# Moving a vector job one step earlier, splitting weight units between tiles, and a weight split on GpSimd

## The edit

In the first stage, parts 0 to 2 of the second vector job run before the products of tile 1 and part 3 before those of tile 2 (before: 0 and 1, then 2, then 3, before tiles 1, 2 and 3), and the turn comes before the products of tile 3 instead of tile 4. The weight units are no longer split in pairs ahead of the norm: VectorE splits unit 0 behind the scaling of tile 0, unit 1 behind that of tile 2, unit 2 after the second job and unit 3 behind the scaling of tile 5; the low part of tile 0 follows unit 0 at once. ScalarE's high parts of units 0 and 1 move apart in the same way, and one wait of VectorE goes. In the sparse attention, ScalarE takes the high parts of four units one a step (steps 2 to 5) instead of together in step 6, and GpSimd takes the low parts instead of VectorE in step 7.

```diff
--- before.py
+++ after.py
@@ -670,6 +670,14 @@
             e.tt(WLO[:, o:o + UNIT], src, WHI[:, o:o + UNIT], ALU.subtract).then_inc(
                 *did("w_lo", ("lo", u)))
 
+    def lo_units_pool(g, units):
+        for u in units:
+            c, col, _, _ = F.units[u]
+            o = (u % UNITS) * UNIT
+            g.wait_ge(*at("hi", u))
+            src = ring[:, (c % RING) * SLOT + col:(c % RING) * SLOT + col + UNIT]
+            g.tt(WLO[:, o:o + UNIT], src, WHI[:, o:o + UNIT], ALU.subtract).then_inc(*did("w_lo_pool", ("lo", u)))
+
     def split_of(p, o=0):
         return WHI[:, p.at:p.at + p.cn], WLO[:, p.at:p.at + p.cn]
 
@@ -901,11 +909,14 @@
             if k < n["tiles"]:
                 for s in segs:
                     scale_dve(v, c, k, s)
-            if n["split"] and k >= 1 and by_dve(c, k - 1):
+            if n["split"] and k >= 1 and by_dve(c, k - 1) and (c or k > 1):
                 for s in segs:
                     low_dve(v, c, k - 1, s)
             if between:
                 between(k)
+            if (c, k) == (0, 0):
+                for s in segs:
+                    low_dve(v, c, 0, s)
 
     def apply_act(a, c, between=None):
         n = NORM[c]
@@ -1635,9 +1646,9 @@
     def gqa_pe(pe):
         st, steps = L["gqa_in"], L["ada0"]
         def second_job(k):
-            for s in {1: (0, 1), 2: (2,), 3: (3,)}.get(k, ()):
+            for s in {1: (0, 1, 2), 2: (3,)}.get(k, ()):
                 ada_part_pe(pe, L["ada_pe"][4 + s], 1, s)
-            if k == 4:
+            if k == 3:
                 ada_turn_pe(pe, 1)
                 give(bank_of["rs", 0])
 
@@ -3223,10 +3234,10 @@
 
     def nsa_act(a):
         for i in range(11):
-            if i == 6:
-                hi_units(a, L["o_out"].first)
             if 1 <= i < 8:
                 nsa_exp_act(a, i)
+            if 2 <= i < 6:
+                hi_units(a, L["o_out"].first[i - 2:i - 1])
             if 2 <= i < 10:
                 nsa_copy(a, i - 2, 1)
             if i >= 4 and i % 2 == 0:
@@ -3234,8 +3245,6 @@
 
     def nsa_dve(v):
         for i in range(1, 10):
-            if i == 7:
-                lo_units(v, L["o_out"].first)
             if i < 8:
                 nsa_max_dve(v, i)
             if 2 <= i <= 8:
@@ -3244,6 +3253,7 @@
                 nsa_copy(v, i - 2, 0)
 
     def nsa_pool(g):
+        lo_units_pool(g, L["o_out"].first)
         for f in range(4):
             g.wait_ge(*at("oh", f))
             g.tt(HLO[:, f, 0:256], h[:, f, 0:256], HHI[:, f, 0:256], ALU.subtract).then_inc(
@@ -3770,9 +3780,11 @@
         first_squares_act(a)
         root_act(a, 0)
         ada_row_act(a, 0, None)
-        hi_units(a, L["gqa_in"].first[0:2])
+        hi_units(a, L["gqa_in"].first[0:1])
 
         def second_job(k):
+            if k == 1:
+                hi_units(a, L["gqa_in"].first[1:2])
             if k == 3:
                 ada_row_act(a, 1, 0)
                 hi_units(a, L["gqa_in"].first[2:4])
@@ -3832,12 +3844,14 @@
         ada_job_dve(v, 0)
 
         def second_job(k):
+            if k in (0, 2):
+                lo_units(v, L["gqa_in"].first[k // 2:k // 2 + 1])
             if k == 3:
-                v.wait_ge(*at("mod0", 0, 0))
                 ada_job_dve(v, 1)
-                lo_units(v, L["gqa_in"].first[2:4])
+                lo_units(v, L["gqa_in"].first[2:3])
                 v.wait_ge(*at("mod", 0, 1))
-        lo_units(v, L["gqa_in"].first[0:2])
+            if k == 5:
+                lo_units(v, L["gqa_in"].first[3:4])
         apply_dve(v, 0, [("mod", 0, 0)], second_job)
         gqa_dve(v)
```

## The program it belongs to

```python
def norm_modulate(h, g, shift, scale):
    return rms_norm(h, g) * (1 + scale) + shift

def first_block(...):
    silu_c, silu_cc = jax.nn.silu(c), jax.nn.silu(c_ctx)
    ...
        sh1, sc1, g1, sh2, sc2, g2 = (a[:, None, :] for a in jnp.split(silu_c @ ada_w[i] + ada_b[i], 6, axis=-1))
        hx = norm_modulate(x, norm1_g[i], sh1, sc1)
        hc = norm_modulate(ctx, norm1_g[i], csh1, csc1)
        ox, oc = gqa_mixer(hx, hc, gqa_w_in[j], ...)       # q, k, v = split(h @ w_in), for x and ctx
    ...

def second_block(...):
    ...
            yc = _nsa(q, kc, vc, ks, vs, kw, vw, gl, ...)  # softmax attention over compressed, selected and windowed keys
            yd = _short_conv(bg, cg, hd, conv_w[i])
            h = h + jnp.concatenate([yc, yd], axis=-1) @ o_w_out[i]
    ...
```

## Baseline

| what | value |
|---|---|
| median of three runs | 2070.64 us (2067.16 to 2074.06) |
| profiled execution, its own time | 2077.58 us |
| its span in the trace | 2075.7 us |
| TensorE busy | 1947.7 us, 94% |
| VectorE busy | 1334.4 us, 64% |
| ScalarE busy | 1073.5 us, 52% |
| GpSimd busy | 280.0 us, 13% |
| chain that ended last | PE 82%, DVE 8%, ACT 4%, issue 3%, POOL 2%, DMA 1% |
| mean granted clock | 0.965 |

### One profiled run, no edit

How to read it: one execution, slowest core, us unless ns; L and a number is a source line. 1 busy time by engine, 2 the same in 40 slices (tenths; PEclk the granted TensorE clock), 3 DMA queues, 4 the chain that set the end, 5 groups by cost and what they waited for, 6 DMA issues and landing times.

```text
span 2075.7 us, 32710 instructions
## 1 busy us (share of the span) xinstructions
PE 1947.7 (94%) x13400; PEld 1659.5 (80%) x13400; DVE 1334.4 (64%) x2036; ACT 1073.5 (52%) x1744; POOL 280.0 (13%) x291
## 2 busy tenths in 40 slices
PE   6999889999999899899999889999988899999998
PEld 3675568888787785899998888999877688888886
DVE  2338545676545558677667556545666688888886
ACT  2346533333334466466555425444445577676774
POOL 1201123010100300332111412111101000000000
PEclk9999999999999899999999999999998999999998
DMA  8332443554222220245553113555542489889794
GB/s 320 127 137 103 163 175 109 183 183 183 110 85 90 88 102 21 89 177 183 203 184 141 43 38 121 200 183 203 202 165 72 177 326 341 324 319 349 303 346 164
DMA packets 52812, 364.81 MB, mean 176 GB/s; under 512 B 5936, under 2 KB 8240, under 8 KB 8880
## 3 DMA queue, kind: packets, MB, share of 16 engines
q1 hardware_dynamic: 50304, 359.68, 46.9%
q10 hardware_dynamic: 2352, 2.96, 0.5%
HBM read 361.57 MB, written 1.05 MB: 175 GB/s over the span
## 4 chain that ended last, share of the span: by engine, by line
PE 82%; DVE 8%; ACT 4%; issue 3%; POOL 2%; DMA 1%; SPq 0%; DVEq 0%; POOLq 0%; ACTq 0%
PE ps L77 22%; PE ps L78 21%; PE ps L79 21%; PE ps L74 15%; DVE WLO L91 3%; PE ps L82 2%; ACT R L85 2%; ACT WHI L85 1%; DVE SM L105 1%; POOL R L91 1%; DMA ring<-W 1%; DVE R L91 1%; POOL h L95 0%; DVE h L88 0%; DVE x L88 0%
## 5 line engine op out<-in xcount | busy, mean ns | idle before, releaser
L91 DVE TENSOR_TENSOR WLO<-ring,WHI 128x1024 fp32r<-128x1024 f32 x566 | 682.2, 1240 | 194.5 <-ACT WHI L85 193.9
L85 ACT ACTIVATE WHI<-ring 128x1024 fp32r<-128x1024 f32 x566 | 577.8, 1052 | 101.7 <-PE ps L79 98.0
L77 PE MATMUL ps<-HHI,WHI 128*128 128x256 f32 (+1 forms) x1584 | 514.4, 325 | 32.2 <-DVE HLO L88 18.0
L78 PE MATMUL ps<-HLO,WHI 128*128 128x256 f32 (+1 forms) x1648 | 526.1, 319 | 0.0
L79 PE MATMUL ps<-HHI,WLO 128*128 128x256 f32 (+1 forms) x1584 | 507.9, 321 | 0.0
L77 PEld LDWEIGHTS ps<-HHI,WHI 128*128 128x128 f32 x1584 | 305.1, 193 | 75.2 <-issue 29.0
L78 PEld LDWEIGHTS ps<-HLO,WHI 128*128 128x128 f32 x1648 | 316.1, 192 | 23.0
L79 PEld LDWEIGHTS ps<-HHI,WLO 128*128 128x128 f32 x1584 | 303.8, 192 | 24.3
L74 PE MATMUL ps<-R 64*64 64x64 f32 (+10 forms) x2448 | 192.7, 291 | 4.5 <-ACT R L85 2.5
L85 ACT ACTIVATE R<-ps,VEC 128x512 f32<-128x512 f32 (+1 forms) x106 | 69.3, 658 | 244.1 <-PE ps L79 242.0
L91 POOL TENSOR_TENSOR R<-R 128x256 f32<-128x256 f32 (+1 forms) x99 | 108.4, 1098 | 544.8 <-ACT R L85 543.6
(11 more groups left out here) (220 smaller groups left out, 2994.6 us busy)
## 6 DMA issues: line engine op xcount, KB each, us to landing
ring<-W SPq DMA_DIRECT2D x340, 1024.0 KB, 4.9
x<-xt SPq DMA_DIRECT2D x2, 1024.0 KB, 6.7
out<-x SPq DMA_DIRECT2D x2, 512.0 KB, 3.9
CR<-const_nsa ACTq DMA_DIRECT2D x1, 560.0 KB, 3.7
CR<-const_rw ACTq DMA_DIRECT2D x1, 448.0 KB, 3.4
CR<-const_gqa ACTq DMA_DIRECT2D x1, 320.0 KB, 10.3
CR<-const_mla ACTq DMA_DIRECT2D x1, 320.0 KB, 2.9
VEC<-vec ACTq DMA_DIRECT2D x1, 314.0 KB, 10.1
```

The source lines that it names most:

```text
L77: self.e.matmul(out, l[0], r[0], start=start, stop=False)
L78: self.e.matmul(out, l[0], r[1], start=False, stop=False)
L85: return self.e.activation(out, in_, func, **kw)
L91: return self.e.tensor_tensor(out, in0, in1, op)
```

## Measured

About level: a run takes 0.25% less time than it did.

The changed kernel took 2067.79 us, the median of 20 runs, against 2073.18 us for 20 runs of the kernel before beside it: the ratio is 0.9975, with a 95% interval of 0.9963 to 0.9987, about 5.2 us off. Single runs of either kernel spread over 16 to 17 us, so single profiles are compared here by stages and not by their spans.

The account below looks back on a forecast made before the run. The prediction took TensorE to stand idle behind VectorE in both stages. From 2070.6 us it took off 6.5 us for the first stage and 3 us for the sparse attention, giving 2061 us, between 2055 and 2068.

Parts of the forecast that it names:

- First product about 1.8 us sooner: First stage: with one weight unit instead of two split ahead, the first product starts about 1.8 us before 31.63 us.
- Restart at 49.8 us with 1.4 us of idleness: First stage, second restart of TensorE's products, after the second vector job: 6.4 us sooner, at 49.8 us, 1.4 us idle.
- GpSimd's low part of tile 5 as the next limit: First stage, sixth tile: GpSimd's low part, ended at 61.04 us before, moves 6 to 7 us sooner and becomes the limit.
- the gain of 6.5 us: First stage as a whole: 6.5 us saved by the earlier restart and the earlier low part of the sixth tile.
- 5.14 us of VectorE's subtractions: Sparse attention: GpSimd takes VectorE's four unit splits between two softmax steps; 3.7 us left after VectorE's wait for transposes.
- 0.7 us for VectorE's instructions slowed beside GpSimd: Sparse attention: slower VectorE instructions beside GpSimd's subtractions may cost 0.7 us of the 3.7 us.
- the 3 us forecast: Sparse attention as a whole: a gain of 3 us from moving the four units' splits to GpSimd.
- the 27 us bound: Sparse attention: GpSimd's four units take 27 us at worst, from about 1552 us, done before o_out near 1591 us.
- slack: Sparse attention: ScalarE's four splits, now one a step, were said to have slack; no size given.
- The strongest way to the other side: Sparse attention: GpSimd's subtractions hold up VectorE's softmax, some 16 us come back, about 2077 us; slower had chance 0.05.

## Afterwards

### Why the prediction was half right

The prediction was 2061 us, 9.6 under the 2070.64 us it started from. Measured were 2067.79 against 2073.18 us, a ratio of 0.9975 (0.9963 to 0.9987), about 5.2 us. The direction was right and the size nearly twice what came.

**The main cause of the gain is the first stage.** With the sparse attention put back in its old order, the ratio to the kernel before was still 0.9975 (0.9961 to 0.9989). With the sparse part alone it was 0.9992 (0.9980 to 1.0004), no gain that these runs resolve. In the first stage the second vector job now ends while tile 3's products run, and TensorE's wait of 5.21 us ahead of tile 4 became 1.17 us.

**Steps of the first stage that held.** First product about 1.8 us sooner: 29.89 instead of 31.63 us. Restart at 49.8 us with 1.4 us of idleness: 49.52 us and 1.17 us. GpSimd's low part of tile 5 as the next limit: TensorE waited 3.06 us for it.

**The step that failed there: the gain of 6.5 us had no price for the clock.** The prediction let GpSimd's low part of tile 5 move 6 to 7 us sooner, from 61.04 us, and took that for the gain. It ended at 55.48 us, 5.6 us sooner, and tile 5's products started at 55.63 instead of 61.48 us. Behind TensorE's wait for it, which the prediction put at no further cost, the matmuls started 0.43 instead of 0.233 us apart, the lower of the clock's two levels (1.2 instead of 2.4 GHz). From tile 5's first product to the end of the block (all eight tiles for the first four output groups) it took 11.31 instead of 8.54 us. These 2.77 us are most of this stage's miss: the block ended 3.1 us sooner. A second profile of the same first stage shows the same 11.31 us. In a third the clock held there, and the block, counted from the turn of the first vector job, was 6.2 us shorter than before the change, near the 6.5 forecast; but the clock fell behind the block, where the same instructions took 16.70 instead of 15.13 us, and 4.7 us were left.

With the wait taken away (tile 5's low part on VectorE) the block was 4.9 us shorter than in the changed kernel. The stretch behind it then took 18.30 instead of 15.13 us, with TensorE busy throughout at a granted clock of 0.81 instead of 1.00, so 1.8 us of the 4.9 stayed. The kernel's ratio was 0.9962 (0.9947 to 0.9977), which these runs do not tell from 0.9975.

The smaller part of this stage's miss is GpSimd itself. It began tile 5 6.7 us sooner (48.90 instead of 55.59 us), but its four instructions took 6.58 instead of 5.45 us. VectorE's subtraction of weight unit 3, which the change moved to that place, held the first of them, 2.38 us long instead of 1.24. With that subtraction and the two behind it held back until GpSimd was done, the four took 4.49 us and TensorE's wait shrank from 3.06 to 0.97 us.

**The sparse stage: what was freed was right, what came back went with the clock.** The forecast took 5.14 us of VectorE's subtractions as worth 3.7 us, since VectorE would then wait for transposes. With those subtractions cut to 64 columns in the old order, the step shrank by 3.86 us. Against that the forecast set 0.7 us for VectorE's instructions slowed beside GpSimd. This term was too small where TensorE's clock was full, and not where it was low. The stage falls into steps from one of VectorE's maxima to the next. The table has the sum of the third to fifth step in us, for one profile each, by the granted clock of the second. Freed is the old order less the cut one, given back the changed order less the cut one:

| clock in step 2 | old order | changed order | subtractions cut to 64 columns | freed | given back | left |
|---|---|---|---|---|---|---|
| 1.00 | 17.28 | 16.02 | 13.27 (on GpSimd) | 4.01 | 2.75 | 1.26 |
| 0.50 | 18.40 | 14.97 | 14.52 (on VectorE) | 3.88 | 0.45 | 3.43 |

At the full clock VectorE stood still in three small tensor_scalar instructions until GpSimd's subtraction ended: 1.20, 0.96 and 1.20 us instead of 0.17. At the low clock VectorE first waited longer for TensorE's transposes (2.56, 0.98 and 1.53 us instead of 0.65, 0.66 and 0.66), and GpSimd's subtraction was over or more nearly so when VectorE came to these instructions: 0.17, 0.63 and 0.32 us. The Trainium skill says in "SBUF — State Buffer", section "Who interferes with whom", that a VectorE tensor_scalar in a two-port mode shares a pair of ports with GpSimd, that whichever of the two issues first keeps it for its whole instruction while the other is blocked, and that a VectorE instruction with two SBUF inputs contends with a GpSimd instruction that reads SBUF. The traces here agree in both directions: 1.20 us for a VectorE instruction of 0.17, and 2.38 us for a GpSimd one of 1.24.

**What two profiles alone would have told wrongly.** The profile before and the one after differ by 3.9 us in the sparse stage, near the 3 us forecast, and that is luck. In the profile before, the clock was low in part of the first step and all of the second (43.93 us for the stage); with the same code for this stage and only the first stage changed, it took 40.52 us. The four profiles with GpSimd's full subtractions gave 39.61 to 40.51 us.

**The smaller steps.** GpSimd's four subtractions took 2.35 or 2.36 us each, far under the 27 us bound, and were done before the output projection. ScalarE's high parts, one a step, did not fit wholly into slack: TensorE waited 0.45, 0.53 and 0.45 us for ScalarE's copies in three steps. The strongest way to the other side, contention with GpSimd, was the right mechanism with a cost of 0.45 to 2.75 us and not 16.

What stays open: which clock the sparse stage has in most runs, and so whether its part is nearer to 1 or to 3 us, and how far the runs differ by the clock alone. The parts add up within the intervals, and not more finely.

### What to carry to other kernels

Moving elementwise work from VectorE to GpSimd frees VectorE only for the time in which its own instructions leave GpSimd alone: look at what VectorE runs beside each GpSimd instruction, down to the 0.17 us ones on its chain, and put the moved work beside instructions that it leaves alone, as here the maxima read from PSUM, or beside idleness. When a wait is shortened, find the next wait on the same engine, price the clock behind it, and follow the gain past the stage's end. Where a stage's clock has two levels, take several profiles and compare those that have the same level in the same step before reading a difference of 3 us.

### What the runs showed of the hardware

- The clock behind like waits differed from run to run. After 3.06 or 3.07 us of waiting ahead of tile 5 it fell in two profiles (0.74 granted over 50 to 60 us in the changed kernel) and held in one (1.00). After 2.43 us of waiting ahead of the transposes of the sparse stage's last weights, these eight transposes took 1.71 to 1.97 us in five profiles and 1.10 us in one.
- The clock also fell in a stretch without a wait. The instructions that follow the first stage's block kept TensorE busy throughout and took 15.13 us at a granted clock of 1.00. In the three profiles of the new first stage where the clock had been full in tile 5, they took 16.70, 16.75 and 18.30 us, at 0.90, 0.90 and 0.81.
- The second step of the sparse stage's old order took 6.60 us at a granted clock of 0.50 and 4.69 us at 1.00, with the same code.
- VectorE's maxima read from PSUM were not slowed by GpSimd: two of them took 1.29 us beside a 2.36 us subtraction (1560.44 us in the changed kernel) and 1.29 us with none (1555.56 us in the profile before).
- A 128x1024 float32 subtraction took GpSimd 2.36 us where nothing held it, and VectorE 1.24 us; a 128x256 one took GpSimd 0.73 us alone and 1.69 us beside VectorE's subtractions. The Trainium skill gives the like ratio in "GPSIMD Engine Reference", section "Elementwise — side-by-side cycle accounting": its table has a float32 tensor_tensor add 1.96 times slower on GpSimd than on VectorE. Here it is 2.36 to 1.24, 1.90 times.
